# Block two's second modulation moved from the neighbourhood attention into block two's first layer

**Profiler page.** One profiled execution on the slowest core, in us unless ns is written; L12 is line 12 of the kernel. 1 busy time (PEld: TensorE's weight loads), 2 busy tenths in 40 slices (PEclk: granted clock), 3 DMA queues, 4 the chain that ended last, 5 costly groups with the idle time before them and its releaser, 6 DMA issues.

```text
span 3005.6 us, 61474 instructions
## 1 busy us (share of the span) xinstructions
PE 2848.5 (95%) x26746; PEld 2696.1 (90%) x26746; DVE 2008.3 (67%) x2887; ACT 1225.4 (41%) x1633; POOL 336.4 (11%) x331
## 2 busy tenths in 40 slices
PE   7999998999999998998999999999999998999999
PEld 4888886999999777988999888999999998988998
DVE  4787685777776796777646865666565576647654
ACT  2222324444444334435544422455454444134543
POOL 5000001201011121004010020020020101000301
PEclk9999998999999998999998999999999999999999
DMA  7354353799996775997655522456575663233664
GB/s 269 124 172 156 115 169 108 221 257 281 259 268 197 221 242 171 266 291 206 180 165 156 156 60 81 113 166 180 164 195 167 169 169 99 86 102 110 182 166 130
DMA packets 747402, 525.18 MB, mean 175 GB/s; under 512 B 19370, under 2 KB 711788, under 8 KB 747004
## 3 DMA queue, kind: packets, MB, share of 16 engines
q1 hardware_dynamic: 743004, 516.18, 59.5%
q0 software_dynamic: 4128, 5.06, 0.6%
HBM read 520.07 MB, written 2.94 MB: 174 GB/s over the span
## 4 chain that ended last, share of the span: by engine, by line
PE 43%; DVE 7%; ACT 5%; issue 5%; DMA 0%; POOL 0%; DVEq 0%; ACTq 0%; SPq 0%; POOLq 0%
PE bank L497 12%; PE bank L499 12%; PE bank L498 12%; ACT weights_hi L467 3%; DVE weights_lo L477 1%; DVE conv_out L2285 1%; PE bank L2460 1%; PE bank L2452 1%; PE bank L2464 1%; PE bank L1451 1%; DVE side_sums_odd L594 0%; PE bank L2359 0%; PE bank L2587 0%; DVE side_sums L594 0%; PE bank L1443 0%
## 5 line engine op out<-in xcount | busy, mean ns | idle before, releaser
L477 DVE TENSOR_TENSOR weights_lo<-weights_raw,weights_hi 128x2048 fp32r<-128x2048 f32 (+3 forms) x414 | 854.4, 2064 | 364.5 <-ACT weights_hi L467 364.2
L467 ACT ACTIVATE weights_hi<-weights_raw 128x2048 fp32r<-128x2048 f32 (+3 forms) x414 | 709.6, 1714 | 641.5 <-PE bank L499 509.9
L497 PE MATMUL bank<-ffn_in_hi,weights_hi 128*128 128x256 f32 x1184 | 342.5, 289 | 18.7 <-DVE ffn_in_lo L1221 8.6
L498 PE MATMUL bank<-ffn_in_lo,weights_hi 128*128 128x256 f32 x1184 | 337.6, 285 | 0.0
L499 PE MATMUL bank<-ffn_in_hi,weights_lo 128*128 128x256 f32 x1184 | 337.4, 285 | 0.0
L499 PE MATMUL bank<-mac_in_hi,weights_lo 128*128 128x256 f32 x1024 | 290.5, 284 | 0.0
L497 PE MATMUL bank<-mac_in_hi,weights_hi 128*128 128x256 f32 x1024 | 288.6, 282 | 1.7 <-DVE mac_prod L2068 1.2
L498 PE MATMUL bank<-mac_in_lo,weights_hi 128*128 128x256 f32 x1024 | 289.9, 283 | 0.0
L497 PE MATMUL bank<-mix_in_hi,weights_hi 128*128 128x256 f32 x960 | 282.1, 294 | 7.9 <-DVE mix_in_lo L1969 3.7
L499 PE MATMUL bank<-mix_in_hi,weights_lo 128*128 128x256 f32 x960 | 274.9, 286 | 0.0
L498 PE MATMUL bank<-mix_in_lo,weights_hi 128*128 128x256 f32 x960 | 274.8, 286 | 0.0
(11 more groups left out here) (438 smaller groups left out, 7063.0 us busy)
## 6 DMA issues: line engine op xcount, KB each, us to landing
weights_raw<-in_ffn_w SPq DMA_DIRECT2D x132, 512.0 KB, 6.3
weights_raw<-in_w_in SPq DMA_DIRECT2D x120, 512.0 KB, 5.1
side_weights<-in_ada_w SPq DMA_DIRECT2D x86, 576.0 KB, 4.4
weights_raw<-in_ffn_wg SPq DMA_DIRECT2D x88, 512.0 KB, 4.0
weights_raw<-in_ffn_wu SPq DMA_DIRECT2D x88, 512.0 KB, 5.3
weights_raw<-in_ffn_wd SPq DMA_DIRECT2D x64, 704.0 KB, 4.5
weights_raw<-in_ffn_w SPq DMA_DIRECT2D x48, 704.0 KB, 7.1
side_weights<-in_ada_w SPq DMA_DIRECT2D x112, 256.0 KB, 3.2
```

The lines of the kernel that those rows point to most:

```text
L467: k.s.activation(k.w_hi[s % HIGHS][:, 0:n], k.raw[s % RING][:, 0:n], ACT.Copy).then_inc(*k.hi.up())
L477: k.v.tensor_tensor(k.w_lo[s % RING][:, 0:n], k.raw[s % RING][:, 0:n], k.w_hi[s % HIGHS][:, 0:n].bitcast(F32), ALU.subtract).then_inc(*k.l ...
L497: k.te.matmul(out, l[0], r[0], start=first, stop=False)
L498: k.te.matmul(out, l[0], r[1], start=False, stop=False)
```

**Timings so far.**

| what | before |
|---|---|
| time, median of 3 runs | 3002.7 us (2999.43 to 3005.7) |
| the profiled execution: its time, its span | 3006.92 us, 3005.6 us |
| TensorE (PE) busy | 2848.5 us (95%) |
| VectorE (DVE) busy | 2008.3 us (67%) |
| ScalarE (ACT) busy | 1225.4 us (41%) |
| low parts of slabs, L477, VectorE | 414 of them, 854.4 us |
| high parts of slabs, L467, ScalarE | 414 of them, 709.6 us |
| HBM over the span | 174 GB/s |

**Computes.**

```python
# block one, layer 1: neighbourhood attention, then swiglu
y_ctx, y_lat = neighbourhood_mixer(a_ctx, a_lat, na_w_qkv, na_rpb, na_w_out, want_ctx)
...
# block two
c_act = jax.nn.silu(c)
for l in range(DEPTH):
    mod = c_act @ ada_w[l] + ada_b[l]
    (sh1, sc1, gt1, sh2, sc2, gt2, sh3, sc3, gt3) = jnp.split(mod, N_ADA, axis=-1)
    f = swiglu_2(modulate_2(rmsnorm(h, ln_ffn1[l]), sh1, sc1), ffn1_wg[l], ffn1_wu[l], ffn1_wd[l])
    h = h + MACARON_WEIGHT * gt1[:, None, :] * f
    u = modulate_2(rmsnorm(h, ln_mix[l]), sh2, sc2)
    h = h + gt2[:, None, :] * hybrid_mixer(u, ...)
    f = swiglu_2(modulate_2(rmsnorm(h, ln_ffn2[l]), sh3, sc3), ffn2_wg[l], ffn2_wu[l], ffn2_wd[l])
    h = h + MACARON_WEIGHT * gt3[:, None, :] * f
return rmsnorm(h, final_norm)
```

**Change tried.** Block two's layer 1 is taken out of block one. Its modulation is cut into 12 blocks of 768 columns instead of 8 of 1152, and done in the two gated feed-forwards of block two's layer 0: 48 steps in each, two and three by turns beside up slabs 6 to 21 and one beside each of the first eight down slabs, with two buffers for the loads (the steps in block one have three). The attention carries no steps any more, and the last feed-forward layer of block one carries 24 in place of 40. The factors of block two (1 + scale times norm weight, half the gate), worked out before for both layers at once, are worked out by layer, those of layer 1 when its blocks are there.

```diff
+SIDE_LATE = 25
+SIDE3 = 768
...
-    for layer in range(2):
-        for block in range(8):
-            steps += [(a["ada_w_2"][layer], i, block * SIDE2, SIDE2, (2 * KD,)) for i in range(KD)]
+    for layer, width in ((0, SIDE2), (1, SIDE3)):
+        for block in range(9 * D // width):
+            steps += [(a["ada_w_2"][layer], i, block * width, width, (2 * KD,)) for i in range(KD)]
...
 def side_place(k, i):
     width = k.sides[i][3]
+    if i >= SIDE_LATE * KD:
+        at = i - SIDE_LATE * KD
+        return at, k.side_late[:, (at % 2) * SIDE3:(at % 2 + 1) * SIDE3]
...
-    free = i - 2 if at >= 3 else (SIDE_RET * KD if i >= SIDE_RET * KD else 0)
+    if i >= SIDE_LATE * KD:
+        free = i - 1 if at >= 2 else i - at
+    else:
+        free = i - 2 if at >= 3 else (SIDE_RET * KD if i >= SIDE_RET * KD else 0)
     k.sy.wait_ge(k.side_done.h, max(free, 0))
...
@@ def dve_pairs(k, m):
         dve_lo(k)
-        if sided:
-            dve_side(k)
         for i in (0, 2):
-            if sided:
-                dve_side(k)
             v.wait_ge(*m.turned.at(4 * n + i + 1))
...
-        if sided:
-            dve_side(k)
         if more:
             dve_project(k, m, n + 1)
-        if sided:
-            dve_side(k)
...
@@ def block_one(k):
-    sides = Sides(SIDE_RET + 14, [1] * 16 + [2] * 6, [1] * 12 + [0] * 4)
+    sides = Sides(SIDE_RET + 8, [1] * KF, [1, 1] + [0] * 14)
...
+def sp_macaron(k, sides):
+    for i, n in enumerate(sides.up + sides.down):
+        sp_slab(k)
+        if i == 2 and sides.up_end:
+            for engine in ("pe", "dve", "act", "pool"):
+                k.sy.wait_ge(*k.before(engine))
+            sp_side(k)
+        for _ in range(n):
+            sp_side(k)
...
@@ def dve_macaron(k, layer, j, following, sides):
     for i in range(KF):
         dve_lo(k)
+        if i == 1 and (layer, j) == (0, 2):
+            dve_factors(k, 1, (0,))
+        if i == 1 and (layer, j) == (1, 0):
+            dve_factors(k, 1, (1, 2))
+        for _ in range(sides.up[i]):
+            dve_side(k)
...
@@ def macaron(k, layer, j, following, inner):
-    sp_macaron(k)
+    sides = NO_SIDES
+    if layer == 0:
+        k.side_late = m.take("side_weights_late" + tag, [P, 2 * SIDE3])
+        k.side_acc_late = [m.take(f"side_sums_late{i}_{tag}", [P, SIDE3]) for i in range(2)]
+        first = SIDE_LATE + 3 * j
+        k.side_limit = (first + 6) * KD
+        sides = Sides(first, [0] * 6 + [2, 3] * 8, [1] * 8 + [0] * 8)
+    sp_macaron(k, sides)
```

More of the change, by code:

```diff
@@ L33 @@
 SIDE2 = 1152
-NA_V_SIDES = [1, 2, 2, 3]
-NA_PAIR_SIDES = 5
-NA_FINISH = {0: 0, 2: 1, 4: 2, 5: 3, 7: 4}
+SIDE_LATE = 25
+SIDE3 = 768
 RET_H, RET_DK, RET_DV = 4, 256, 512
@@ L390, in __init__ @@
         self.side_taken, self.side_read = [], None
+        self.side_limit = SIDE_LATE * KD
         self.n = {e: 0 for e in ("sp", "act", "dve", "pe", "turn", "side_sp", "side_dve")}
@@ L556, in sp_side @@
     i = k.n["side_sp"]
-    if i >= len(k.sides):
+    if i >= k.side_limit:
         return
@@ L572, in side_sums @@
         return k.side_acc[0][:, b % 4 * SIDE1:(b % 4 + 1) * SIDE1]
+    if b >= SIDE_LATE:
+        return k.side_acc_late[b % 2][:, :]
     return k.side_acc[1 - b % 2][:, 0:SIDE2]
@@ L606, in side_target @@
         return [k.mods1[:, 1, c:c + n, 0]], k.par[:, 1, c + 6 * KD:c + 6 * KD + n]
-    l, c = (b - SIDE_M2) // 8, (b - SIDE_M2) % 8 * 9
-    return [k.mods2[:, l, c:c + 9]], k.par[:, 2 + l, c:c + 9]
+    l, n, c = (0, 9, (b - SIDE_M2) * 9) if b < SIDE_LATE else (1, SIDE3 // P, (b - SIDE_LATE) * (SIDE3 // P))
+    return [k.mods2[:, l, c:c + n]], k.par[:, 2 + l, c:c + n]
 def side_bank(k):
@@ L1405, with __init__ @@
 class Pairs:
-    def __init__(self, k, kind, pairs, block):
-        self.kind, self.pairs, self.block = kind, pairs, block
+    def __init__(self, k, kind, pairs):
+        self.kind, self.pairs = kind, pairs
         self.na = kind == "na"
@@ L1426, in width @@
         return 2 * T if self.na else (tt + 1) * P
-    def finishes(self, n):
-        return self.block is not None and n in NA_FINISH
     def turn(self, k, n, what):
@@ L1435, in turn @@
         return k.pairs0 + 1 + 2 * n + (n + 1 < self.pairs) + shift
-    def side_bank(self, k):
-        return k.GB[(k.pairs0 + 1) % 2][1]
     def keys(self, k, bank, e, tt):
@@ L1517, in pe_pairs @@
             te.wait_ge(k.ev.h, k.pairs0 + 2)
-        if m.finishes(n):
-            pe_side_finish(k, m.block + NA_FINISH[n], m.side_bank(k))
         more = n + 1 < m.pairs
@@ L1581, in dve_pairs @@
         dve_project(k, m, 0)
-    sided = m.block is not None
     for n in range(m.pairs):
@@ L1595, in dve_pairs @@
                 *m.normed.up())
-        if m.finishes(n):
-            dve_side_finish(k, m.block + NA_FINISH[n], m.side_bank(k))
         if not m.na and more:
@@ L1628, in sp_na @@
         sp_slab(k)
-        for _ in range(NA_V_SIDES[j]):
-            sp_side(k)
     for n in range(NA_H // 2):
         sp_slab(k)
-        for _ in range(NA_PAIR_SIDES):
-            sp_side(k)
     for _ in range(4):
@@ L1659, in out_half, with pe_residual_out @@
     return bank[c][:, 0:T] if i == 0 else bank[0][:, c * T:(c + 1) * T]
-def pe_residual_out(k, x, kc, ready, block=None):
+def pe_residual_out(k, x, kc, ready):
     for i in range(4):
@@ L1672, in pe_residual_out @@
         m.then_inc(*k.used.up())
-        if block is not None and i == 1:
-            pe_side_finish(k, block)
 def pe_values(k, w, bank, half, parts, ready=None):
@@ L1708, in pe_na @@
     pe_pairs(k, m)
-    pe_residual_out(k, k.pair_out, KD, lambda n: m.out_lo.at(n + 1), m.block + 5)
+    pe_residual_out(k, k.pair_out, KD, lambda n: m.out_lo.at(n + 1))
 def act_na(k, m):
@@ L1769, in dve_na @@
                                    hx[:, n, :], ALU.mult, ALU.add).then_inc(*(k.ev if c else k.ln_in).up())
-        if i == 1:
-            dve_side_finish(k, m.block + 5)
 def block_one(k):
@@ L1845, in block_one @@
     k.pair_pt = k.hid.rearrange("p (e s) t -> p e s t", e=2)
-    pairs = Pairs(k, "na", NA_H // 2, SIDE_RET + 8)
+    pairs = Pairs(k, "na", NA_H // 2)
     k.pairs0, k.pair_slab0 = k.t0 + 3, 0
@@ L1970, in dve_norm, with pe_macaron @@
                                    x[0][:, i - 1, :].bitcast(F32), ALU.add, ALU.subtract).then_inc(*k.norm_lo.up())
-def sp_macaron(k):
-    sp_ffn(k, NO_SIDES)
-def pe_macaron(k):
+def sp_macaron(k, sides):
[7 more added lines that the diff above has]
+            sp_side(k)
+def pe_macaron(k, sides):
     te, x = k.te, k.x
@@ L1999, in pe_macaron @@
         m.then_inc(*k.used.up())
+        if i in sides.up_end:
+            pe_side_finish(k, sides.up_end[i])
     for i in range(4 * KD // 2):
@@ L2007, in pe_macaron @@
         m.then_inc(*k.used.up())
+        if i in sides.down_end:
+            pe_side_finish(k, sides.down_end[i])
 def act_macaron(k, layer, j, following):
@@ L2042, in act_macaron, with dve_factors, dve_macaron @@
             act_chunk(k, i // 2, following)
-def dve_macaron(k, layer, j, following):
+def dve_factors(k, layer, js):
+    for j in js:
+        sc = k.mods2[:, layer, (3 * j + 1) * KD:(3 * j + 2) * KD]
+        gt = k.mods2[:, layer, (3 * j + 2) * KD:(3 * j + 3) * KD]
+        g0 = (9 + j * 2 + layer) * KD
+        k.v.wait_ge(*k.last("dve"))
+        k.v.scalar_tensor_tensor(sc, sc, 1.0, k.par[:, 2, g0:g0 + KD], ALU.add, ALU.mult).then_inc(*k.dve.up())
+        if j != 1:
+            k.v.tensor_scalar(gt, gt, 0.5, None, ALU.mult).then_inc(*k.dve.up())
+def dve_macaron(k, layer, j, following, sides):
     v = k.v
@@ L2063, in dve_macaron @@
             v.tensor_tensor(k.mid[1][:, i, :], x, k.mid[0][:, i, :].bitcast(F32), ALU.subtract).then_inc(*k.mid_lo.up())
+            if i in sides.up_end:
+                dve_side_finish(k, sides.up_end[i])
             continue
@@ L2082, in dve_macaron @@
         dve_lo(k)
+        for _ in range(sides.down[i]):
+            dve_side(k)
+        if i in sides.down_end:
+            dve_side_finish(k, sides.down_end[i])
         if i % 2 == 1:
@@ L2771, in dve_begin_two @@
     v.wait_ge(*k.before("pe"))
[L2772 to L2779, removed]
+    dve_factors(k, 0, (0, 1, 2))
     v.memset(k.rms, 0.0).then_inc(*k.mods2_ready.up())
@@ L2880, in macaron @@
     k.prod = [m.take(f"mac_prod{i}_{tag}", [P, T]) for i in range(2)]
-    sp_macaron(k)
+    sides = NO_SIDES
[6 more added lines that the diff above has]
+    sp_macaron(k, sides)
     act_macaron(k, layer, j, following)
-    dve_macaron(k, layer, j, following)
+    dve_macaron(k, layer, j, following, sides)
     pool_macaron(k)
-    pe_macaron(k)
+    pe_macaron(k, sides)
     k.settle()
@@ L2961, in mixer @@
     k.settle()
-    pairs = Pairs(k, "da", KB, None)
+    pairs = Pairs(k, "da", KB)
     k.pairs0, k.pair_slab0 = k.t0, 0
```

**Forecast.** The prediction took TensorE as the bound wherever VectorE keeps up, elsewhere a VectorE and ScalarE loop. Its sum was 3002.7 - 23 (gain) + 68 (cost in two gated feed-forwards), about 3048 us, range 3004 to 3082.

**Outcome.** Slower: a run takes 2.3% more time than it did.

The changed kernel takes 3068.81 us (median of 4 runs, 3068.1 to 3069.93) against 3001.06 us before on the same chip: a ratio of 1.0226, with a 95% interval of 1.021 to 1.0241. It is 67.8 us slower.

What follows compares the result with a forecast made beforehand.

Steps and rivals of the forecast that it cites:

- a stall of 68 us: Block two's first-layer gated feed-forwards: late steps cost 34 us in each, twice that in all; the range allowed half being hidden.
- A loop of VectorE and ScalarE: Up slabs: where VectorE does not keep up, product, casts, low part and side steps set the pace, 4.9 us without steps.
- Two slabs with five steps: Gated feed-forward up slabs: 2 x 4.9 + 5 x 0.95 = 14.6 us against 12.5.
- the third step's load: Gated feed-forwards: it starts only after the first step, lands in about 3.7 us, 1 us hidden: 2.7 us more.
- Two buffers are the cause of the waits: Late steps' loads: with only two buffers the third load starts after the first step is done, costing 2.7 us more.
- The pace without steps: Gated feed-forward up slabs: 12.5 us per two slabs, with 6.24 us per slab taken as TensorE's own pace.
- A lead of 5 us at the start of each feed-forward: Gated feed-forwards with late steps: about 5 us of lead at the start, taken off the 39 us cost of each.
- the predicted 34 us: Cost per gated feed-forward with late steps: 4.8 us per two slabs, 39 us, less about 5 us of lead.
- The steps beside down slabs: Gated feed-forwards: the eight steps beside down slabs should be covered, adding no cost.
- The gain of 23 us: Stages relieved of steps: about 9 us in the feed-forward before block two plus 14 us in the attention.
- 9 predicted: Feed-forward layer before block two: cutting six slabs from two steps to one gives about 9 us back.
- The 14 us: Attention: gain from removing its steps, taken from 20.6 us of TensorE idle time, part being layer norm and softmax.

**Why the prediction held, and which terms of it were off.**

The main cause: block two's layer-1 modulation was moved into two gated feed-forwards whose up slabs (those of the gate and up columns) became 51.4 and 47.9 us longer, while the rest of the kernel became only 36.1 us shorter (measured with all of these late steps left out: 2966.1 us against 3002.2). There every weight slab goes round a loop through two engines. VectorE multiplies gate by up, ScalarE casts this product and only then casts the next weight slab, and VectorE takes that slab's low part, does the slab's modulation steps and multiplies again. Two or three steps per slab lengthen this loop past TensorE's pace, and TensorE, which had waited 0.3 us for VectorE's product in the first of these feed-forwards, now waits 27.9 us for it. With all loads but the first two of each feed-forward left out, the steps alone still cost 29.6 us in the first of them; waiting for their loads makes up the other 21.8 of 51.4 us. In sum: 51.4 + 47.9 - 36.1 = 63.2 us; the medians differ by 67.8 us, the spans of the two profiled executions (3066.9 and 3005.6 us) by 61.3.

The direction and the mechanism were right; that the size came out as near as it did is partly luck, because a cost and a gain were both put too low. The prediction said 3048 us, within 3004 to 3082, and the time is 3068.8. (Half of a stall of 68 us either way, as the range was explained, would be 3014 to 3082; its lower end was put 10 us further down.) Its steps in turn:

- A loop of VectorE and ScalarE, not either engine's throughput, sets the pace: shown. With ScalarE casting the next slab before the product, and three load buffers, the kernel took 3014.9 us in place of 3036.0 with the three buffers alone, and VectorE's wait for the cast in the first of these feed-forwards fell from 19.6 to 1.3 us. VectorE's steps were the same.
- Two slabs with five steps would take 14.6 us without waits, plus 2.7 us for the third step's load, 17.3 in all: right. From the first slab with steps on, the 16 up slabs take 169.2 - 5 x 6.18 = 138.3 us, 17.3 per two, and 14.6 with the loads left out. The parts fit less well than the sums. A step took 1.02 us and not the 0.95 scaled from its width. A load took 4.4 us to land in the median and not 3.7, and second loads were late too, by 0.98 us in one slab.
- Two buffers are the cause of the waits: shown. A third buffer, with one load more started ahead, brought 3068.8 down to 3036.0 us.
- The pace without steps, 12.5 us for two slabs: this is the step that failed in size. It came from 6.24 us per slab in the last feed-forward of block one, taken for TensorE's own pace. That pace was the same loop with one step in it: the loop without steps takes 4.9 us and the step 1.41. TensorE's own pace for such a slab is 5.76 us, which the gated feed-forward showed before, and at which TensorE ran in that layer too as long as it could draw ahead.
- A lead of 5 us at the start of each feed-forward: there was none. The first six up slabs pass at 6.18 us each, and the next ones then caught up at 4.91. A step there costs its full length. Over these 16 slabs the kernel before took 117.8 - 30.9 = 86.9 us, 10.9 for two. With 10.9 in place of 12.5, and no lead, the predicted 34 us (8 x 4.8 is 38.4, put as 39, less 5) become 8 x (17.3 - 10.9) = 51 us, as measured in the first (51.4) and nearly in the second (47.9).
- The steps beside down slabs are covered: right. From the first low part to the start of the next mixer the stage grew by 51.4 us, and so did its up slabs alone.
- The gain of 23 us: measured 36 with all late steps left out. The last feed-forward of block one gave 9.8 us (9 predicted). The attention gave 25.0 and not 14: a pair of heads went from 18.6 to 16.0 us. The 14 us were a share of TensorE's recorded idle time, 20.6 us. But it was VectorE that had set the pace there, busy 121.4 of 131.7 us while the pairs ran. TensorE's idle time fell by 16.4 us, to 4.2, and TensorE lost the 432 column sums of the steps as well, 4.7 us of work. The remaining 4 us are not accounted for.

The forecast's miss is 21 us. By these terms it had 31 us too little cost (68 for 99.3) and 13 us too little gain, which leaves 18 of it.

**What to carry to other kernels.**

Before work is put beside the slabs of another stage, follow one slab round all engines: the length of that loop, with the work in it, is to be held against TensorE's pace, not VectorE's busy share, which leaves room that the loop does not have. Take TensorE's pace from slabs where VectorE is seen waiting for it; a steady rhythm of VectorE beside a TensorE that is busy all the time can still be the loop's, for as long as TensorE can draw ahead. Count load buffers by the most steps that follow each other at once, here three (and a shorter loop wanted its loads sooner still), and look at the engine order of two independent casts first: a change of order on ScalarE gave 21 us here.

**What the runs showed of the hardware that was not expected.**

TensorE can be busy all the time while another engine sets the rhythm beside it. These rows are the kernel before in the last feed-forward of block one, where VectorE's slabs follow at 6.24 us: the first row covers ten of these periods, the second a later stretch.

```profile
core 0: us, PE busy (x) PEld busy (x) DVE busy (x) ACT busy (x) POOL busy (x), PEclk, DMA share, GB/s
1186.00:1248.40 62.40, 62.40 (x588) 62.24 (x587) 43.37 (x41) 25.95 (x32) 0.00 (x0) 1.00 0.92 262
```

```profile
1260.00:1280.00 20.00, 18.99 (x155) 18.28 (x154) 13.86 (x15) 8.26 (x11) 0.00 (x0) 1.00 0.92 255
```

The 62.40 us busy are real work. Of the 588 products 72 are short column sums; the other 516, at 48 per slab, are 10.75 slabs, while VectorE went through ten. TensorE kept its own pace of 5.76 us and drew ahead of VectorE's products by about 0.5 us per slab. Only from about 1260 us on did it have to wait for them and fall into the rhythm of 6.24 us. A busy TensorE in the first of these stretches therefore did not show that its pace was 6.24 us.

A side step has a fixed cost that narrowing does not take away: 1.02 us for 768 columns and 0.35 us for 128, so about 0.22 us beside about 1.04 ns per column. By these two numbers a step of 1152 columns takes 1.42 us, and 1.41 were measured. The Trainium skill's page "VectorE: DVE Perf Modes", section "The TRN2 errata — SBUF-src ops pay a fixed extra latency per instruction", says that VectorE operations that read from SBUF run slower than specified by a fixed cost per instruction. The runs agree that there is a fixed part; how much of the 0.22 us lies above the specification no run here shows.

With three buffers and a shorter loop (steps cut to 128 columns), loads became the limit again: 3011 us, where 2984 were reached with nearly all of these loads left out. Whether the DMA engines' rate or the order in which SyncE issues slabs and step loads sets this was not tried.
